# A hybrid decoder trunk on eight cores: another order of loads, window sums and first projection chunks

## The chip, the cores and the metric

The kernel runs on the eight cores of one Trainium2 chip, as one program per core. Each core works on one prompt of 2048 tokens and on 16 of the 128 sample sequences (64 tokens); nothing is exchanged between cores. The metric is the device time of one execution, in microseconds, of the slowest core. The time around the span of the slowest core, from its first to its last instruction, belongs to it.

## The reference

One layer, width 1024. Tokens are normalised (RMS), multiplied by norm_g and projected by w_in (1024 x 3072) into six parts of 512 columns: b, c, u, za, v, zb. Group A is a gated convolution of width 3, group B a causal pooling with windows of 2, 4, 8 and 16 tokens over four channel groups of 128. The joined result goes through w_out, is added to the input and normalised again.

```python
proj = jnp.einsum('bsd,de->bse', h, w_in)                  # b_g, c_g, u, z_a, v, z_b
cu = c_g * u
y_a = b_g * conv3(cu) * silu(z_a)
pooled = (windowed mean of v, windows 2/4/8/16) - v        # per channel group
y_b = einsum(pooled, pool_w[g]) * pool_scale * silu(z_b)
y   = einsum(concat(y_a, y_b), w_out);  out = rmsnorm(x + y, final_g)
```

The last two rows of cu and the last fifteen of v are outputs too, for the prompt and for the samples, whose earlier rows come in as state.

## The kernel before, in words

The 2048 tokens are worked on in four blocks (b = 0 to 3) of 512 tokens, each of four tiles of 128 (xt, gs = 0 to 15). The 64 sample tokens are tile 16, called S as a block, and ride along with block 0. Weights lie in SBUF as bf16 (w_in_bf, w_out_bf) and are cast on the way by GpSimd's transfers.

**A block.** A tile is squared and summed on ScalarE (L552), GpSimd takes the power -1/2 (rstd, L915), VectorE scales it to bf16 (L714 for tiles 0 to 3, in halves, L704 for others), TensorE transposes it (L376, L387) and the result is copied to hT, for tiles 0 to 3 half by ScalarE (L569) and half by VectorE (L720). Then come the projection chunks (project, L391 to L416): a chunk is 128 output columns for all tokens of the block, eight matmuls of 512 tokens in one of four PSUM banks pP. The order is CHUNKS (L235): v for channel groups 3, 2, 1, 0, the sample's v, zb (with the sample's), and for j = 0 to 3 the chunks u, c, za, b, each followed by its sample chunk. A chunk must wait for the reading of the chunk four places before it, which had its bank; ScalarE reads v, zb, u and za, VectorE reads c (times_c, L759) and b (in conv, L777).

**Group B.** From v_ext GpSimd forms the window sums (L955) by doubling, group 3 (window 16) in four additions, down to group 0 in one. VectorE makes the difference from them (pool_diff, L727 to L743), TensorE maps it (pool_map, L424), VectorE scales (pool_out, L749).

**Order.** Every engine runs one list in order, written out by hand, with semaphores between the lists. VectorE's list for block 0 has all four pool_diff(0, g) ahead of pool_out(0, 3) and times_c(0, 0):

```python
847             for g in GS_DOWN:
848                 pool_diff(0, g)
849             for j in range(4):
850                 pool_out(0, 3 - j, pW[:, :], (0, 3 - j))
851                 times_c(0, j)
```

ScalarE's first_tap (L630) of a j follows take_u, waits for times_c and stands before take_za. At the start TensorE runs matmuls on zeros (keep_busy, L361) between the transposes.

**Loads.** SyncE's queue carries the gain row, x tiles 0 to 3, the sample tile, the constants and the pooling state sp; when piece 6 of w_in has landed, tiles 4 and 5, when piece 7 has, tiles 6 and 7, then the final gain and the sample rows once more (xh). GpSimd's queue carries w_in in ten pieces (W_PIECES, L28: four v chunks, two pairs of zb, and one piece of four chunks for each j), pool_w between them, and the two halves of w_out behind the window sums. GpSimd issues these from the same in-order list as its rstds and sums (L966 to L987).

Of the kernel before, what the change touches and what calls it, by code (L numbers as in the profile page):

```python
# [13 lines left out]
NKC = 8  # L14
# [10 lines left out]
S = 4  # L25
NXS = 8

W_PIECES = [[(COL_V + 128 * g, 128)] for g in GS_DOWN] + [[(COL_ZB + 256, 256)], [(COL_ZB, 256)]] + [  # L28
    [(COL_U + 128 * j, 128), (COL_C + 128 * j, 128), (COL_ZA + 128 * j, 128), (COL_B + 128 * j, 128)]
    for j in range(4)]  # L30
# [62 lines left out]
def build_program():  # L93
# [24 lines left out]
    with contextlib.ExitStack() as es:  # L118
# [117 lines left out]
        for b in range(4):  # L236
            CHUNKS += [(x, "v", g) for x in GROUP[b] for g in GS_DOWN]
            CHUNKS += [(x, "zb", g) for g in GS_DOWN for x in GROUP[b]]
            for j in range(4):
                CHUNKS += [(x, kind, j) for kind in ("u", "c", "za", "b") for x in GROUP[b]]  # L240
# [25 lines left out]
        a_ev = Count(sem("a_ev"), SUBS[:9])  # L266
# [7 lines left out]
        d_ev = Count(sem("d_ev"), range(4))  # L274
# [17 lines left out]
        m_x = [sem(f"m_x{i}") for i in range(NXS)]  # L292
        m_xs = sem("m_xs")
# [22 lines left out]
        def x_landed(gs):  # L316
            return (m_xs, 16) if gs == 16 else (m_x[gs % NXS], 16 * (gs // NXS + 1))
# [34 lines left out]
        def _(t):  # L352
# [27 lines left out]
            def transposes(gs, q):  # L380
                m = rows(gs)
                pe.wait_ge(d_xs.sem, d_xs.n(gs))
                if gs == 16:
                    pe.wait_ge(d_ev.sem, d_ev.n(2))
# [4 lines left out]
                ins.then_inc(pe_tr.up(gs), 1)  # L389

            def project(b, kind, i):  # L391
# [7 lines left out]
                elif place < 2:  # L399
                    pe.wait_ge(d_g.sem, d_g.n(place))  # L400
# [4 lines left out]
                if kind == "v":  # L405
                    for gs in ([16] if b == S else range(4 * b, 4 * b + 4)):
# [3 lines left out]
                        pe.wait_ge(a_ev.sem, a_ev.n(gs))  # L410
                        if gs < 4:
                            pe.wait_ge(d_ev.sem, d_ev.n(gs))
# [22 lines left out]
            def out_matmul(b, gs, h, i):  # L435
# [8 lines left out]
                if i == 0:  # L444
                    pe.wait_ge(m_wo[h], 16)
                    before = bank_before(gs, h)
                    if before:
                        pe.wait_ge(d_th.sem, d_th.n(before))
                    else:
                        pe.wait_ge(d_ev.sem, d_ev.n(3))  # L450
# [38 lines left out]
            keep_busy(4)  # L489
            first_transposes(3)  # L490
            for g in GS_DOWN:
                project(0, "v", g)
                if g == 1:
                    transposes(16, 0)
            for g in GS_DOWN:
                project(S, "v", g)
            for g in GS_DOWN:
                project(0, "zb", g)
                project(S, "zb", g)
# [36 lines left out]
        def _(t):  # L536
# [34 lines left out]

            def evacuate(gs):
# [68 lines left out]
            first_evacuate(2)  # L641
            first_evacuate(3)
            square("x", 16)
            for g in GS_DOWN:
                take_v(0, g)
                if g == 1:
                    evacuate(16)
            for g in GS_DOWN:
                take_v(S, g)
            for g in GS_DOWN:  # L650
                take_zb(0, g)
                take_zb(S, g)
            for j in range(4):
# [40 lines left out]
        def _(t):  # L694
# [145 lines left out]
            for gs in range(3):  # L840
                first_normalise(gs + 1)
                first_evacuate(gs)
# [57 lines left out]
        def _(t):  # L900
# [9 lines left out]

            def rstd(kind, gs):
# [65 lines left out]
            t.dma_start(out=pw[:].rearrange("p g d -> p (g d)"), in_=pw_d).then_inc(m_pw, 16)  # L977
            rstd("x", 16)
# [29 lines left out]
        def _(t):  # L1008
            sp = Engine(t)

            def load_x(gs):
                if gs == 16:
                    t.dma_start(out=xt_s[0:64, :], in_=xs_d[:, :]).then_inc(m_xs, 16)
                    return
# [146 lines left out]
```

## Time and profile before

| | us |
|---|---|
| median of 3 runs | 265.79 |
| lowest, highest | 263.42, 266.36 |
| the profiled execution | 265.13 |
| its span on the slowest core (core 4) | 263.6 |
| spans of the cores | 261.7 to 263.6 |

Busy times of engines are shares of the span of that one core. TensorE is busy 247.8 us of it (94%), VectorE 165.4 us (63%), ScalarE 96.5 us, GpSimd 86.2 us. The busy share of the sixteen transfer engines is high in the first quarter of the span and low behind it.

### The profile page before, as it was taken

How to read it: one execution, taken by the hardware profiler on the slowest of the kernel's cores; microseconds unless marked ns; L12 is line 12 of the kernel's file. 1: busy time of each engine (PE TensorE's matmuls, PEld its weight loads, DVE VectorE, ACT ScalarE, POOL GpSimd, SP SyncE). 2: the span in 40 equal slices, each digit the busy share in tenths (PEclk: the TensorE clock that was granted, in tenths of full speed). 3: DMA queues.
4: the chain of work that ended last, by engine and by line, in shares of the span. 5: the costliest groups of instructions: out<-in, count | busy, mean ns of one | idle time of the engine just before them, and what ended most of it. 6: DMA issues, size and time to landing. Idle time of an engine off the chain costs nothing.

```text
span 263.6 us, 4311 instructions; the slowest of 8 cores (261.7 to 263.6 us)
## 1 busy us (share of the span) xinstructions
PE 247.8 (94%) x1322; PEld 115.5 (44%) x1348; DVE 165.4 (63%) x275; ACT 96.5 (37%) x181; POOL 86.2 (33%) x108
## 2 busy tenths in 40 slices
PE   6979979999999999999989999999999999999980
PEld 2334535555445444444434444444444444444430
DVE  1772746667895754878867447888667228656473
ACT  4553322344347544442123561442134332222141
POOL 1689872002001589200001795000013980000020
PEclk9999999999999999999999999999999999999998
DMA  6999999999940597111104960112114200000034
GB/s 157 250 185 164 170 175 182 206 192 200 187 122 3 193 348 219 42 44 40 40 0 162 254 210 15 44 46 46 31 80 160 87 0 0 0 0 3 1 159 159
DMA packets 18584, 30.14 MB, mean 114 GB/s; under 512 B 11073, under 2 KB 12353, under 8 KB 17794
## 3 DMA queue, kind: packets, MB, share of 16 engines
q1 hardware_dynamic: 16690, 21.35, 26.7%
q0 software_dynamic: 1872, 8.52, 20.1%
q8 instruction: 11, 0.18, 0.3%
q14 instruction: 11, 0.09, 0.1%
HBM read 27.05 MB, written 9.24 MB: 138 GB/s over the span
## 4 chain that ended last, share of the span: by engine, by line
PE 74%; DMA 11%; DVE 7%; issue 3%; POOL 2%; ACT 1%; DVEq 0%; SPq 0%; POOLq 0%; ACTq 0%
PE pP L414 53%; PE pP L463 10%; PE pO L463 8%; DMA w_in_bf<-w_in 8%; DMA xt<-xp 3%; DVE xsb L704 2%; PE pW L424 1%; DVE sa L777 1%; DVE A L770 1%; ACT A L630 1%; POOL w_in_bf L905 1%; DVE mix L749 1%; POOL rx L915 1%; PE pT L387 1%; PE pO L458 1%
## 5 line engine op out<-in xcount | busy, mean ns | idle before, releaser
L414 PE MATMUL pP<-hT,w_in_bf 128*128 128x512 bf16 x748 | 170.1, 379 | 3.8 <-DMA w_in_bf<-w_in 1.9
L414 PEld LDWEIGHTS pP<-hT,w_in_bf 128*128 128x128 bf16 x768 | 73.8, 98 | 89.1 <-issue 3.5
L552 ACT ACTIVATE junk<-xt 128x1025 bf16<-128x1025 f32 (+1 forms) x32 | 33.9, 1059 | 41.0 <-DVE xt L796 35.0
L915 POOL TENSOR_TENSOR rh<-ssh,neghalf 128x1 f32<-128x1 f32 x16 | 8.8, 547 | 101.2 <-ACT junk L552 100.1
L915 POOL TENSOR_TENSOR rx<-ssx,neghalf 128x1 f32<-128x1 f32 (+1 forms) x17 | 11.5, 678 | 61.6 <-ACT junk L552 61.6
L630 ACT ACTIVATE A<-cu_ext,consts_sb 128x512 f32<-128x512 f32 x16 | 11.5, 721 | 52.4 <-DVE cu_ext L759 50.0
L463 PE MATMUL pO<-w_out_bf,mix 128*128 128x512 bf16 x127 | 29.2, 379 | 1.2 <-DVE mix L781 1.1
L463 PE MATMUL pP<-w_out_bf,mix 128*128 128x512 bf16 x123 | 28.8, 379 | 0.3
L955 POOL TENSOR_TENSOR s2buf<-v_ext 128x526 f32<-128x526 f32 (+3 forms) x16 | 22.9, 1432 | 1.9
L823 DVE SCALAR_TENSOR_TENSOR xt<-xt,rh,fgb 128x1024 f32<-128x1024 f32 x15 | 20.7, 1378 | 3.6 <-POOL rh L915 3.6
L770 DVE SCALAR_TENSOR_TENSOR A<-cu_ext,consts_sb,A 128x512 f32<-128x512 f32 x16 | 12.0, 751 | 14.9 <-ACT A L630 14.9
L463 PEld LDWEIGHTS pO<-w_out_bf,mix 128*128 128x128 bf16 x128 | 12.3, 98 | 16.1 <-issue 2.0
L463 PEld LDWEIGHTS pP<-w_out_bf,mix 128*128 128x128 bf16 x128 | 12.4, 98 | 14.4
L606 ACT ACTIVATE cu_ext<-pP 128x512 f32<-128x512 f32 x16 | 9.5, 595 | 24.0 <-PE pP L414 24.0
L704 DVE SCALAR_TENSOR_TENSOR xsb<-xt,rx,gb 128x1024 bf16<-128x1024 f32 (+1 forms) x13 | 16.5, 1278 | 1.4 <-POOL rx L915 1.4
L955 POOL TENSOR_TENSOR s4buf<-s2buf 128x524 f32<-128x524 f32 (+5 forms) x15 | 16.0, 1065 | 2.1
L796 DVE TENSOR_TENSOR xt<-pP,xt 128x512 f32<-128x512 f32 x16 | 11.0, 688 | 9.0 <-PE pP L463 9.0
L796 DVE TENSOR_TENSOR xt<-pO,xt 128x512 f32<-128x512 f32 x16 | 10.6, 686 | 7.6 <-PE pO L463 7.6
L590 ACT ACTIVATE v_ext<-pP 128x512 f32<-128x512 f32 x16 | 9.5, 594 | 15.4 <-PE pP L414 15.4
L597 ACT ACTIVATE sbz<-pP 128x512 f32<-128x512 f32 x16 | 9.6, 597 | 14.7 <-PE pP L414 14.3
L759 DVE TENSOR_TENSOR cu_ext<-pP,cu_ext 128x512 f32<-128x512 f32 x16 | 11.0, 685 | 5.8 <-PE pP L414 5.7
L749 DVE SCALAR_TENSOR_TENSOR mix<-pW,consts_sb,sbz 128x512 bf16<-128x512 f32 x16 | 11.9, 746 | 3.6 <-PE pW L424 3.6
(96 smaller groups left out, 192.8 us busy)
## 6 DMA issues: line engine op xcount, KB each, us to landing
xt<-xp SPq DMA_DIRECT2D x16, 512.0 KB, 6.3
yp<-xt SPq DMA_DIRECT2D x15, 512.0 KB, 3.3
w_in_bf<-w_in POOLq DMA_DIRECT2D x4, 1024.0 KB, 28.7
w_out_bf<-w_out POOLq DMA_DIRECT2D x2, 1024.0 KB, 37.4
w_in_bf<-w_in POOLq DMA_DIRECT2D x4, 256.0 KB, 9.1
w_in_bf<-w_in POOLq DMA_DIRECT2D x2, 512.0 KB, 12.4
fgb<-fg SPq DMA_DIRECT2D x1, 512.0 KB, 32.7
yp<-xt SPq DMA_DIRECT2D x2, 256.0 KB, 3.0
```

The costliest lines, as they stand in the source:

```text
L414: ins = t.matmul(bank[:, 0:n], lhsT=w_in[:, off + kc * width:off + kc * width + 128], rhs=hT_of(b)[:, kc, 0:n], start=(kc == 0), stop=(kc ...
L463: ins = t.matmul(out_bank(gs, h)[0:m, :], lhsT=mix_of(b)[:, kc, c0:c0 + m], rhs=w_out[:, h, kc, :], start=(i == 0), stop=(i == 7))
L552: t.activation(out=junk[0:m, 0:D + 1], in_=with_eps(gs), func=AF.Square, scale=1.0 / ROOT_D, accum_out=dst[0:m, gs:gs + 1]).then_inc(a_sq. ...
L630: t.activation(out=A_of(b, j), in_=cu(b, j, 0, ntok(b)), func=AF.Copy, scale=cw[:, 3 * j:3 * j + 1]).then_inc(a_t1.up((b, j)), 1)
L704: t.scalar_tensor_tensor(out=xsb[q][0:m, :], in0=xtile(gs)[0:m, :], scalar=rx[0:m, gs:gs + 1], in1=gb[0:m, :], op0=ALU.mult, op1=ALU.mult) ...
L749: t.scalar_tensor_tensor(out=mix_of(b)[:, 4 + g, :], in0=bank, scalar=psc[:, g:g + 1], in1=sbz_of(b, g), op0=ALU.mult, op1=ALU.mult).then_ ...
L759: t.tensor_tensor(out=cu_new(b, j), in0=bank_of(c), in1=cu_new(b, j), op=ALU.mult).then_inc(d_ch.up(c), 1)
L770: t.scalar_tensor_tensor(out=A, in0=cu(b, j, u, u + n), scalar=cw[:, 3 * j + 1:3 * j + 2], in1=A, op0=ALU.mult, op1=ALU.add).then_inc(d_ow ...
L796: t.tensor_tensor(out=x, in0=out_bank(gs, h)[0:m, :], in1=x, op=ALU.add).then_inc(d_th.up((gs, h)), 1)
L823: t.scalar_tensor_tensor(out=xtile(gs)[0:m, :], in0=xtile(gs)[0:m, :], scalar=rh[0:m, gs:gs + 1], in1=fgb[0:m, :], op0=ALU.mult, op1=ALU.m ...
L915: t.tensor_tensor(out=dst[0:m, gs:gs + 1], in0=src[0:m, gs:gs + 1], in1=neghalf[0:m, :], op=ALU.pow).then_inc(done.up(gs), 1)
L955: ins = t.tensor_tensor(out=wsb[ww][:, lo:hi], in0=in0, in1=in1, op=ALU.add)
```

## The change

The v chunks of groups 3, 2 and 1 are computed in two parts, tokens 0 to 383 and 384 to 511; the first part of group 3 stands ahead of the transposes of tile 3. ScalarE copies both halves of tile 2. The weights have fourteen pieces: zb in single chunks, j = 0 and 1 in two halves (u and c, za and b). The first two are asked for as soon as the gain row has landed. The sample's transposes stand behind two zb chunks, and its v and zb chunks between the last two. Its square on ScalarE comes after take_v(0, 2). The sample tile, sp, tiles 4 to 7 and the final gain move from SyncE's queue to GpSimd's, and five requests stand between the window sums. SyncE's two waits for weights go, and xh is asked for right behind the constants. Cut, with "..." for what is left out (renamed counters of semaphores, the helper first_evacuate_2 that copies the two halves of tile 2 with 256 to 383 as columns, square("x", 6) left where it was):

```diff
-W_PIECES = [[(COL_V + 128 * g, 128)] for g in GS_DOWN] + [[(COL_ZB + 256, 256)], [(COL_ZB, 256)]] + [
+W_PIECES = [[(COL_V + 128 * g, 128)] for g in GS_DOWN] + [[(COL_ZB + 128 * g, 128)] for g in GS_DOWN] + [
+    [(a + 128 * j, 128), (b + 128 * j, 128)] for j in range(2) for a, b in ((COL_U, COL_C), (COL_ZA, COL_B))] + [
     [(COL_U + 128 * j, 128), (COL_C + 128 * j, 128), (COL_ZA + 128 * j, 128), (COL_B + 128 * j, 128)]
-    for j in range(4)]
+    for j in range(2, 4)]
...
-            CHUNKS += [(x, "v", g) for x in GROUP[b] for g in GS_DOWN]
-            CHUNKS += [(x, "zb", g) for g in GS_DOWN for x in GROUP[b]]
+            CHUNKS += [(b, "v", g) for g in GS_DOWN]
+            for g in GS_DOWN:
+                CHUNKS += [(b, "zb", g)]
+                if b == 0 and g < 2:
+                    CHUNKS += [(S, kind, x) for x in (2 * g + 1, 2 * g) for kind in ("v", "zb")]
...
+            def project_first(i, lo, hi):
+
+                c = (0, "v", i)
+                bank = pP[PLACE[c]]
+                if PLACE[c] < 2:
+                    pe.wait_ge(d_g.sem, d_g.n(PLACE[c]))
+                for gs in range(lo // 128, hi // 128):
+                    evacuated(gs)
+                piece, off, width = W_TABLE[COLS["v"] + 128 * i]
+                pe.wait_ge(m_w[piece], 16)
+                for kc in range(NKC):
+                    ins = t.matmul(bank[:, lo:hi], lhsT=w_in[:, off + kc * width:off + kc * width + 128],
+                                   rhs=hT[0][:, kc, lo:hi], start=(kc == 0), stop=(kc == NKC - 1))
+                if hi == 512:
+                    ins.then_inc(pe_ch.up(c), 1)
...
             keep_busy(4)
+            project_first(3, 0, 384)
             first_transposes(3)
-            for g in GS_DOWN:
-                project(0, "v", g)
-                if g == 1:
-                    transposes(16, 0)
-            for g in GS_DOWN:
-                project(S, "v", g)
-            for g in GS_DOWN:
+            project_first(2, 0, 384)
+            project_first(1, 0, 384)
+            for g in (3, 2, 1):
+                project_first(g, 384, 512)
+            project_first(0, 0, 512)
+            project(0, "zb", 3)
+            project(0, "zb", 2)
+            transposes(16, 0)
+            for g in (1, 0):
                 project(0, "zb", g)
-                project(S, "zb", g)
+                for x in (2 * g + 1, 2 * g):
+                    project(S, "v", x)
+                    project(S, "zb", x)
...
             first_evacuate(1)
-            first_evacuate(2)
+            first_evacuate_2()
             first_evacuate(3)
+            take_v(0, 3)
+            take_v(0, 2)
             square("x", 16)
-            for g in GS_DOWN:
-                take_v(0, g)
-                if g == 1:
-                    evacuate(16)
-            for g in GS_DOWN:
-                take_v(S, g)
-            for g in GS_DOWN:
+            take_v(0, 1)
+            take_v(0, 0)
+            take_zb(0, 3)
+            take_zb(0, 2)
+            evacuate(16)
+            for g in (1, 0):
                 take_zb(0, g)
-                take_zb(S, g)
+                for x in (2 * g + 1, 2 * g):
+                    take_v(S, x)
+                    take_zb(S, x)
...
+                if j == 3:
+                    square("x", 5)
                 take_za(0, j)
                 take_za(S, j)
                 if j == 2:
                     square("x", 4)
-                    square("x", 5)
...
-            for gs in range(3):
-                first_normalise(gs + 1)
-                first_evacuate(gs)
+            first_normalise(1)
+            first_evacuate(0)
+            first_normalise(2)
+            first_evacuate(1)
+            first_normalise(3)
             first_evacuate(3)
...
+            def load_x(gs):
+                t.dma_start(out=xt[gs][:, :], in_=xp[gs * 128:(gs + 1) * 128, :]).then_inc(m_xq[gs - 4], 16)
...
+            pool.wait_ge(m_g, 16)
+            w_piece(0)
+            w_piece(1)
             rstd("x", 0)
-            w_piece(0)
+            w_piece(2)
             rstd("x", 1)
-            w_piece(1)
+            w_piece(3)
+            w_piece(4)
             rstd("x", 2)
-            w_piece(2)
-            w_piece(3)
+            t.dma_start(out=xt_s[0:64, :], in_=xs_d[:, :]).then_inc(m_xs, 16)
+            w_piece(5)
             rstd("x", 3)
-            w_piece(4)
-            w_piece(5)
             w_piece(6)
-            t.dma_start(out=pw[:].rearrange("p g d -> p (g d)"), in_=pw_d).then_inc(m_pw, 16)
-            rstd("x", 16)
             w_piece(7)
             w_piece(8)
             w_piece(9)
-            for g in GS_DOWN:
-                window_sums(0, g)
+            t.dma_start(out=pw[:].rearrange("p g d -> p (g d)"), in_=pw_d).then_inc(m_pw, 16)
+            t.dma_start(out=v_ext_s[:, :, 0:240], in_=sp_d).then_inc(m_sp, 16)
+            w_piece(10)
+            w_piece(11)
+            rstd("x", 16)
+            window_sums(0, 3)
+            w_piece(12)
+            window_sums(0, 2)
+            w_piece(13)
+            load_x(4)
+            window_sums(0, 1)
+            load_x(5)
+            load_x(6)
+            window_sums(0, 0)
             w_out_half(0)
+            load_x(7)
             w_out_half(1)
+            t.dma_start(out=fgb[:], in_=fg_d).then_inc(m_fg, 16)
...
-            for gs in (0, 1, 2, 3, 16):
+            for gs in range(4):
                 load_x(gs)
             t.dma_start(out=consts[:], in_=const_d).then_inc(m_const, 16)
-            t.dma_start(out=v_ext_s[:, :, 0:240], in_=sp_d).then_inc(m_sp, 16)
-            sp.wait_ge(m_w[6], 16)
-            load_x(4)
-            load_x(5)
-            sp.wait_ge(m_w[7], 16)
-            load_x(6)
-            load_x(7)
-            t.dma_start(out=fgb[:], in_=fg_d).then_inc(m_fg, 16)
             load_sample_halves()
```

## Rows read from the trace of the kernel before

**Rows 1.** The spans of the cores: us, mean granted TensorE clock.
```profile
core 4: 263.6 us, clock 0.996
```

**Rows 2.** The page: busy time of TensorE; transfer engines in 40 slices, tenths.
```profile
PE 247.8 (94%) x1322; PEld 115.5 (44%) x1348; DVE 165.4 (63%) x275; ACT 96.5 (37%) x181; POOL 86.2 (33%) x108
...
DMA  6999999999940597111104960112114200000034
```

**Rows 3.** Timeline, TensorE: start, length, engine, line, out<-in, count [idle before, releaser].
```profile
4.23 3.78 PE L358 MATMUL pP<-hT,ones_row 1*128 1x512 f32 x4
...
17.58 3.40 PE L414 MATMUL pP<-hT,w_in_bf 128*128 128x512 bf16 x15 [0.89 <-DVE hT L720]
...
25.49 1.40 PE L414 MATMUL pP<-hT_s,w_in_bf 128*128 128x64 bf16 x32
...
36.02 1.89 PE L414 MATMUL pP<-hT,w_in_bf 128*128 128x512 bf16 x8 [1.30 <-DMA w_in_bf<-w_in]
...
42.12 1.89 PE L414 MATMUL pP<-hT,w_in_bf 128*128 128x512 bf16 x8
```

**Rows 4.** Timeline, ScalarE: square of tile 3, a copy of tile 2.
```profile
12.46 1.06 ACT L552 ACTIVATE junk<-xt 128x1025 bf16<-128x1025 f32 x1 [0.55 <-DMA xt<-xp]
...
14.18 0.60 ACT L569 ACTIVATE hT<-pT 128x512 bf16<-128x512 bf16 x1
```

**Rows 5.** Timeline, GpSimd: requests for weights, first and last sum of the prompt.
```profile
6.89 0.73 POOL L905 DMA_DIRECT2D w_in_bf<-w_in  x1
...
14.60 1.64 POOL L905 DMA_DIRECT2D w_in_bf<-w_in  x3
...
18.43 1.65 POOL L905 DMA_DIRECT2D w_in_bf<-w_in  x3
20.15 1.06 POOL L955 TENSOR_TENSOR s2buf<-v_ext 128x526 f32<-128x526 f32 x1
...
32.16 1.55 POOL L955 TENSOR_TENSOR s2buf<-v_ext 128x512 f32<-128x512 f32 x1
```

**Rows 6.** Timeline, VectorE: last copy of tile 3; pool_diff(0,0), pool_out(0,3), times_c(0,0).
```profile
16.79 0.42 DVE L720 COPY hT<-pO 128x512 bf16<-128x512 bf16 x1 [0.30 <-PE pO L376]
...
34.20 0.69 DVE L727 SCALAR_TENSOR_TENSOR pooled<-s2buf,v_ext 128x512 bf16<-128x512 f32 x1
...
35.53 0.17 DVE L743 COPY v_ext<-v_ext 128x15 f32<-128x15 f32 x1
38.55 0.75 DVE L749 SCALAR_TENSOR_TENSOR mix<-pW,consts_sb,sbz 128x512 bf16<-128x512 f32 x1 [2.85 <-PE pW L424]
40.26 0.69 DVE L759 TENSOR_TENSOR cu_ext<-pP,cu_ext 128x512 f32<-128x512 f32 x1 [0.97 <-PE pP L414]
```

**Rows 7.** Landings after the request: x tiles 2 and 3; weight pieces 4 and 5.
```profile
L1017 SPq DMA_DIRECT2D xt<-xp x2: 432/432/432, 2.3 to 2.8; - x2
...
DMA to landing us min/median/max: 7.8/8.7/9.5
...
DMA to landing us min/median/max: 11.1/12.4/13.6
```

**Rows 8.** Transfer queues at 6 to 8, 10 to 12, 12 to 14 us: packets, MB, share.
```profile
q1 hardware_dynamic: 83, 0.30, 57.1%
...
q1 hardware_dynamic: 281, 0.51, 91.9%
...
q0 software_dynamic: 102, 0.20, 70.4%
q1 hardware_dynamic: 193, 0.18, 35.9%
```

**Rows 9.** TensorE's start on cores 0 and 1; core 0's engines, then granted clock, 18 to 20.
```profile
17.99 7.03 PE L414 MATMUL pP<-hT,w_in_bf 128*128 128x512 bf16 x24 [1.93 <-DMA w_in_bf<-w_in]
...
18.00:20.00 2.00, 2.00 (x6) 0.76 (x7) 1.50 (x2) 0.00 (x0) 1.45 (x3) 0.54 1.04 157
...
18.65 5.34 PE L414 MATMUL pP<-hT,w_in_bf 128*128 128x512 bf16 x24 [0.68 <-DVE hT L720]
```

**Rows 10.** Landing of w_out's first half after its request at 33.7; TensorE's first use.
```profile
DMA to landing us min/median/max: 33.5/33.5/33.5
...
68.24 3.62 PE L463 MATMUL pO<-w_out_bf,mix 128*128 128x512 bf16 x16
```

More of the change, by code:

```diff
@@ L265, in build_program @@
         a_sq = Count(sem("a_sq"), SQ)
-        a_ev = Count(sem("a_ev"), SUBS[:9])
+        a_ev = Count(sem("a_ev"), [0, 1, (2, 0)] + SUBS[2:9])
         a_ch = Count(sem("a_ch"), [c for c in CHUNKS if c[1] in ("v", "zb", "u", "za")])
@@ L273, in build_program @@
         d_xs = Count(sem("d_xs"), HALVES + list(range(8, 16)))
-        d_ev = Count(sem("d_ev"), range(4))
+        d_ev = Count(sem("d_ev"), [0, 1, 3])
         d_ch = Count(sem("d_ch"), [c for c in CHUNKS if c[1] in ("c", "b")])
@@ L292, in build_program @@
         m_x = [sem(f"m_x{i}") for i in range(NXS)]
+        m_xq = [sem(f"m_xq{i}") for i in range(4, 8)]
         m_xs = sem("m_xs")
@@ L316, in x_landed @@
         def x_landed(gs):
-            return (m_xs, 16) if gs == 16 else (m_x[gs % NXS], 16 * (gs // NXS + 1))
+            if gs == 16:
+                return m_xs, 16
+            if gs in range(4, 8):
+                return m_xq[gs - 4], 16
+            return m_x[gs % NXS], 32 if gs in range(8, 12) else 16
         def out_bank(gs, h):
@@ L382, in transposes @@
                 pe.wait_ge(d_xs.sem, d_xs.n(gs))
-                if gs == 16:
-                    pe.wait_ge(d_ev.sem, d_ev.n(2))
                 pe.wait_ge(a_ev.sem, a_ev.n(gs) - 1)
@@ L389, in transposes, with evacuated @@
                 ins.then_inc(pe_tr.up(gs), 1)
+            def evacuated(gs):
+                pe.wait_ge(a_ev.sem, a_ev.n(gs))
+                if gs in (0, 1, 3):
+                    pe.wait_ge(d_ev.sem, d_ev.n(gs))
+            def project_first(i, lo, hi):
[12 more added lines that the diff above has]
+                    ins.then_inc(pe_ch.up(c), 1)
             def project(b, kind, i):
@@ L398, in project @@
                     pe.wait_ge(evac(was).sem, evac(was).n(was))
-                elif place < 2:
-                    pe.wait_ge(d_g.sem, d_g.n(place))
                 if kind == "v" and i < 2 and b in (1, 2, 3):
@@ L409, in project @@
                             continue
-                        pe.wait_ge(a_ev.sem, a_ev.n(gs))
-                        if gs < 4:
-                            pe.wait_ge(d_ev.sem, d_ev.n(gs))
+                        evacuated(gs)
                 for kc in range(NKC):
@@ L449, in out_matmul @@
                     else:
+                        pe.wait_ge(a_ev.sem, a_ev.n(3))
                         pe.wait_ge(d_ev.sem, d_ev.n(3))
@@ L570, in first_evacuate, with first_evacuate_2 @@
                              func=AF.Copy).then_inc(a_ev.up(gs), 1)
+            def first_evacuate_2():
+                for h in range(2):
+                    act.wait_ge(pe_tr.sem, pe_tr.n((2, h)))
+                    t.activation(out=hT[0][:, 4 * h:4 * h + 4, 256:384], in_=first_bank(2, h),
+                                 func=AF.Copy).then_inc(a_ev.up((2, 0) if h == 0 else 2), 1)
             def evacuate(gs):
@@ L1011, in load_x @@
             def load_x(gs):
-                if gs == 16:
-                    t.dma_start(out=xt_s[0:64, :], in_=xs_d[:, :]).then_inc(m_xs, 16)
-                    return
                 if gs >= NXS:
```

## The prediction

> **What bounds the kernel now.** I read the spans of the cores first: the profiled core 4 is the slowest with 263.6 us [rows 1]. The page gives TensorE 94% of the span, and the transfer engines are full from about 7 us to 73 us [rows 2]. So TensorE is the bound, and what can be won or lost is time in which it has nothing to do. Its timeline puts that at the front: the first projection begins at 17.58 us, and behind it come waits for weights, the last and largest 1.30 us before the u chunk at 36.02 [rows 3]. After that the pieces of block 0 follow each other without a wait. Three chains feed them, and the change touches all three: x tile 3 through ScalarE and VectorE, the transfers, and GpSimd's window sums. The sums have slack today, and its size is the main thing to see. The last sum of the prompt is done at 32.16 + 1.55 = 33.7 us [rows 5]. VectorE's in-order list then holds pool_diff(0,0), pool_out(0,3) and times_c(0,0). VectorE is through the first at 35.7 us and then idles for TensorE, 2.85 us before pool_out and 0.97 us before times_c [rows 6]. times_c empties the bank that the b chunk of j = 0 writes, and that chunk begins at 42.12 us [rows 3].
>
> **The start of the projections.** Today it needs both halves of tile 3. After the change the first 384 columns need tiles 0 to 2 only, but ScalarE copies both halves of tile 2, behind square(x, 3) and the copy of tile 1. With tile 3 landing as now, 2.8 + 9.5 = 12.3 us [rows 7], the square starts at 12.46 and takes 1.06, so the copy of tile 1 starts at 13.52, the two new ones at 14.18 and (0.66 later, the same spacing) 14.84, ending at 15.44 [rows 4]. From the end of today's last copy, 16.79 + 0.42 [rows 6], to the first projection is 0.37 us, so the start, S, is 15.8 us, 1.8 earlier, and it now hangs on tile 3's landing plus 3.4 us.
>
> **Weights asked for earlier.** Piece 0 is asked for today at 6.9 us, piece 1 behind rstd(x, 1) [rows 5]. Now they wait for the gain row, which is there before its matmul at 4.23 us [rows 3], so they leave at 4.2 us or before, the second 0.6 to 0.7 later. That ends before rstd(x, 0), which ran just ahead of the request at 6.9, so it is not held up. Today the queue of the x tiles is alone until 12 us, filling 92% of the engines, and the weights' packets first appear at 12 [rows 8], 5 us after the request. With the same 5 us they appear at 9.2, in the middle of tiles 2 and 3. A 1.05 MB request takes 28.8 - 25.7 = 3.1 us: the first two of the three asked for from 14.60 us on, 0.57 apart [rows 5], landed after 11.1 and 13.6 us [rows 7]. So pieces 0 and 1 together are 3.1 us of the engines. Tile 3 is late by 0 us (they start behind it) to 3.1 us (all before it). I take 1.6, the middle, since 43% of the engines stood idle from 6 to 8 us [rows 8], which gives some of it back. Then S is 17.4 us. The Trainium skill (DMA: Bandwidth & Descriptors, Queues, rings and completion order) says that an engine takes turns between queues, a whole packet from each; by that both pieces would go in between the tiles, which is the 3.1 end, S 18.9, and another 1.5 us in the sum. The row of both queues served side by side from 12 us on agrees with the turns, and none here shows their size; this end is part of the forecast's range and has about a third of its chance.
>
> **The v chunks.** 24 matmuls more, at the 0.056 us of the 128-column transposes where a quarter of a 512-column one is 0.054: under 0.1 us, nothing. From S: three chunks of 384 columns (1.30 each), tile 3's transposes 0.45, three of 128 columns (0.45 each), v0 and zb3 and zb2 at 1.73 each, sample transposes 0.33, two zb chunks with four sample chunks each (1.73 + 1.45, the latter being 32 small matmuls in [rows 3]). Then at j = 0 u, c and za with their sample chunks (2.09 each) and the pool map 0.22. The b chunk could begin at S + 24.05, that is 41.45, already 0.7 before today's. The waits for weights are gone in this, since u and c are now a piece of their own, half of the one waited for until 36.02.
>
> **The sample square and the sums.** This is what I believe decides. rstd(x, 16) stands ahead of the first window sum on GpSimd, and its square now stands on ScalarE behind take_v(0,3) and take_v(0,2). The chunk v3 is whole at S + 1.3 + 0.45 + 2.6 + 0.45 = S + 4.8. Two copies (0.60, then 0.5 apart), the square with its read-out 1.15 and an rstd of 0.56 with hand-offs [rows 4] put the first sum at S + 7.8 = 25.2, against 20.15 today: 5.05 later. GpSimd is past its eight requests from piece 6 on (0.56 each) by S + 3.3, so they are covered by that wait. Within the sums it now issues five requests (pieces 12 and 13, x tiles 4, 5, 6). Three in a row cost 1.65 today [rows 5], so 5 x 0.56 = 2.8 us; nothing covers them, as the sums are one in-order list. The last sum ends at 33.7 + 5.05 + 2.8 = 41.6. Then pool_diff(0,0) with its small operations 1.6, pool_out 0.75, times_c 0.69, hand-offs 0.2 [rows 6], and the b chunk begins at 44.8. Behind the wait times_c stands all of conv(0,0), and ScalarE's first_tap(0,0) with take_za(0,0) waits for times_c too; their work is some 5.8 us in a period of 8.06, so they catch up and no second stall follows. Against 42.12 today: **+2.7 us**.
>
> **The clock.** TensorE idles 3.3 us there. On core 0 it idled 1.93 us after a thin stretch, and the granted clock of the next two microseconds was 0.54, a mean between the levels 1.2 and 2.4 GHz; its 24 matmuls took 7.03 us where core 1, after 0.68 us, took 5.34 [rows 9]. The idle 1.30 us before 36.02 on core 4 cost nothing, as its chunk took the usual 1.89 [rows 3]. I put one such fall at **+1.7 us** (ends 0 and 3.4, a second one being possible at S); 3.3 us is beyond the row that fell.
>
> **The rest, at nothing.** x tiles 4 to 7 and the final gain through GpSimd's queue: covered, as tile 4 is first read near 59 us. xh, 0.26 MB, now goes at the start, under 1 us of the engines, behind the x tiles. square(x, 5) before take_za(0,3): 1.25 us, where DVE's product needs take_za only at 68.35 and it would be ready at 68.2. The first half of w_out lands today at 33.7 + 33.5 = 67.2, needed at 68.24 [rows 10]; TensorE comes later than that, so the margin holds. If the front did gain, this would stop it near 2 us.
>
> **Sum.** The profiled execution took 265.13 us: its span of 263.6 and 1.5 around it; it lies 0.7 below the median 265.79. 265.13 + 2.7 + 1.7 = 269.5 us.
>
> **Rivals.** *The sums bind, x is not late.* S 15.8, last sum 33.7 + 3.45 + 2.8 = 40.0, b chunk 43.2: +1.1, so 266.2, or 267.9 with a clock fall. For it: the engines' idle share before 8 us and x tiles first in line. Against: weights asked for 2.7 us earlier and more must be fetched at some time. *The front gains.* One mechanism: the requests among the sums cost GpSimd's list nothing. The last sum then ends at 37.2, the b chunk begins at 40.4: -1.7, 263.4 us. It decides as soon as the last sum ends before 38.9 us. Against it is that the sums and rstds today begin only when the requests ahead of them have ended. *GpSimd is held at its requests.* Today eleven are asked for by 20 us, then it would be fifteen; if each of the five among the sums waits for a place, a landing of 1.6 to 3.1 us instead of 0.56, that is +5 to +12 on the sums, 275 us or more. No row shows such a wait.
>
> **Numbers.** Forecast 0.50, first rival 0.32, the gain 0.10, held requests 0.08. 80% lie between 265.8 (first rival, a little under its sum) and 272.7 (tile 3 late by 3.1 us and two clock falls: 265.13 + 4.2 + 3.4). The likeliest case alone: 267.8 to 272.7. 1% is about what a measurement of this kernel can tell from no change, 2.66 us. Slower by more: the forecast without its lowest end and the held requests, 0.54. Within: the first rival, that low end and half of the gain, 0.41. Faster: 0.05.
>
> **What would show it.** Right: on VectorE an idle stretch before pool_diff(0,0), released by GpSimd's s2buf, and TensorE waiting before the b chunk of j = 0 for cu_ext of VectorE; GpSimd's first sum near 25 us; tile 3 landing at 13.5 to 15.4 us; no wait for w_in anywhere. Wrong: the last sum done before 38.9 us, or tile 3 landing by 12.5 us with the clock at 1.00 from 40 to 50 us. The whole falls if TensorE passes that b chunk before 42.1 us, or if it waits longer for transfers past 60 us than today.

## The result: 1.85% slower, and the profile after

The changed kernel takes 269.78 us (median of 4 runs, 269.07 to 270.25) against 265.55 us of the kernel before in the same session: a ratio of 1.0185, 95% interval 1.0154 to 1.0215. The forecast was 269.5 us. The profiled execution took 270.25 us; its slowest core is now core 1. Here and below, executions in which the cores of a die ran at a much lower clock (289 us and more) are left out of the times and ratios.

First the spans and the granted clock of the cores; the clock is lower than the 0.996 of [rows 1] on all of them; nearest to it is core 7, the only one whose clock did not fall behind the wait shown below.

```profile
core 0: 265.2 us, clock 0.988
core 1: 268.5 us, clock 0.981
...
core 4: 267.5 us, clock 0.983
...
core 7: 265.3 us, clock 0.994
```

The timeline of TensorE on core 4, the core whose rows stand ahead of the prediction (start, length, engine, line, operation, count, idle before and its releaser). It answers to [rows 3].

```profile
17.22 1.46 PE L415 MATMUL pP<-hT,w_in_bf 128*128 128x384 bf16 x8 [1.31 <-ACT hT L607]
...
24.63 3.62 PE L439 MATMUL pP<-hT,w_in_bf 128*128 128x512 bf16 x16
...
44.51 3.57 PE L439 MATMUL pP<-hT,w_in_bf 128*128 128x512 bf16 x8 [3.78 <-DVE cu_ext_s L801]
```

The last of these rows is the b chunk of j = 0. It begins at 44.51 us instead of 42.12, behind an idle time of 3.78 us that VectorE's times_c ends (of the small sample chunk, which follows the large one on the same list). And its eight matmuls take 3.57 us instead of 1.89. Both waits for weights are gone. Why times_c is late is on the timelines of the same core, GpSimd's first and VectorE's second; they answer to [rows 5, 6].

```profile
25.25 0.56 POOL L962 TENSOR_TENSOR rx<-ssx,neghalf 64x1 f32<-64x1 f32 x1 [4.56 <-ACT junk L583]
25.79 1.05 POOL L1002 TENSOR_TENSOR s2buf<-v_ext 128x526 f32<-128x526 f32 x1
26.99 1.86 POOL L1002 TENSOR_TENSOR s4buf<-s2buf 128x524 f32<-128x524 f32 x1
...
35.52 0.57 POOL L949 DMA_DIRECT2D w_in_bf<-w_in  x1
36.08 0.54 POOL L956 DMA_DIRECT2D xt<-xp  x1
...
39.95 1.05 POOL L1002 TENSOR_TENSOR s2buf<-v_ext 128x512 f32<-128x512 f32 x1
```

```profile
25.91 2.01 DVE L746 SCALAR_TENSOR_TENSOR xsb<-xt,rx,gb 64x1024 bf16<-64x1024 f32 x1 [6.26 <-POOL rx L962]
...
39.80 1.23 DVE L778 TENSOR_TENSOR tmpfix<-s4buf,invcnt 128x3 f32<-128x3 f32 x1
...
41.51 0.69 DVE L769 SCALAR_TENSOR_TENSOR pooled<-s2buf,v_ext 128x512 bf16<-128x512 f32 x1
...
43.02 0.75 DVE L791 SCALAR_TENSOR_TENSOR mix<-pW,consts_sb,sbz 128x512 bf16<-128x512 f32 x1
43.68 0.68 DVE L801 TENSOR_TENSOR cu_ext<-pP,cu_ext 128x512 f32<-128x512 f32 x1
```

GpSimd idles 4.56 us for the sample's square, begins the sums at 25.79 us (20.15 before) and ends the last at 41.00 (33.71 before). On VectorE pool_diff(0,0), pool_out(0,3) and times_c(0,0) now stand shoulder to shoulder, where [rows 6] had 2.85 and 0.97 us of idle time between them.

There is no idle time in front of pool_diff(0,0) either. It begins 0.5 us behind the last sum on all eight cores, and 0.49 us behind it in the kernel before (34.20 and 33.71). Between the two stand the small operations of group 1 on VectorE. The first of them, tmpfix at 39.80 us, takes 1.23 us where its counterpart for group 0 takes 0.16, and it ends at 41.03, 0.03 us behind the last sum. So the wait for the sum shows here as a long busy time of a tiny operation, not as an idle time with a releaser.

### The profile page after: what moved, and what is told of

Its sections match the earlier page's. It is cut to its first block, busy times and chain, and to the rows that moved or that the text cites. A ratio compares the mean times of both kernels' runs of the same rounds, so it can differ in the third digit from the quotient of the medians.

```text
span 268.5 us, 4391 instructions; the slowest of 8 cores (265.2 to 268.5 us)
## 1 busy us (share of the span) xinstructions
PE 252.7 (94%) x1372; PEld 118.4 (44%) x1372; DVE 167.5 (62%) x274; ACT 96.4 (36%) x182; POOL 91.1 (34%) x119
## 4 chain that ended last, share of the span: by engine, by line
PE 74%; DVE 9%; DMA 5%; issue 4%; POOL 3%; ACT 2%; DVEq 1%; SPq 1%; POOLq 0%; ACTq 0%
PE pP L439 51%; PE pP L489 10%; PE pO L489 8%; DMA xt<-xp 5%; PE pP L415 2%; DVE xsb L746 2%; POOL s4buf L1002 1%; PE pW L449 1%; DVE sa L819 1%; DVE tmpfix L778 1%; DVE cu_ext L801 1%; DVE A L812 1%; POOL s2buf L1002 1%; ACT A L668 1%; POOL s8buf L1002 1%
## 5 line engine op out<-in xcount | busy, mean ns | idle before, releaser
L439 PE MATMUL pP<-hT,w_in_bf 128*128 128x512 bf16 x736 | 166.0, 382 | 3.0 <-DVE cu_ext_s L801 3.0
L439 PEld LDWEIGHTS pP<-hT,w_in_bf 128*128 128x128 bf16 x736 | 71.3, 98 | 87.2 <-issue 5.0
L962 POOL TENSOR_TENSOR rx<-ssx,neghalf 128x1 f32<-128x1 f32 (+1 forms) x17 | 9.8, 582 | 62.4 <-ACT junk L583 62.4
L865 DVE SCALAR_TENSOR_TENSOR xt<-xt,rh,fgb 128x1024 f32<-128x1024 f32 x15 | 20.7, 1378 | 3.6 <-POOL rh L962 3.6
L1002 POOL TENSOR_TENSOR s2buf<-v_ext 128x526 f32<-128x526 f32 (+3 forms) x16 | 21.5, 1345 | 1.4
L746 DVE SCALAR_TENSOR_TENSOR xsb<-xt,rx,gb 128x1024 bf16<-128x1024 f32 (+1 forms) x13 | 17.3, 1335 | 6.3 <-POOL rx L962 6.3
L1002 POOL TENSOR_TENSOR s4buf<-s2buf 128x524 f32<-128x524 f32 (+5 forms) x15 | 17.2, 1145 | 2.2
L635 ACT ACTIVATE sbz<-pP 128x512 f32<-128x512 f32 x16 | 9.5, 597 | 14.4 <-PE pP L439 14.1
L819 DVE TENSOR_TENSOR sa<-pP,sa 128x512 f32<-128x512 f32 x16 | 11.0, 687 | 3.8 <-PE pP L439 3.8
```

The costliest lines, as they stand in the source:

```text
L439: ins = t.matmul(bank[:, 0:n], lhsT=w_in[:, off + kc * width:off + kc * width + 128], rhs=hT_of(b)[:, kc, 0:n], start=(kc == 0), stop=(kc ...
L746: t.scalar_tensor_tensor(out=xsb[q][0:m, :], in0=xtile(gs)[0:m, :], scalar=rx[0:m, gs:gs + 1], in1=gb[0:m, :], op0=ALU.mult, op1=ALU.mult) ...
L819: t.tensor_tensor(out=sa_of(b, j), in0=bank_of(c), in1=sa_of(b, j), op=ALU.mult).then_inc(d_ch.up(c), 1)
L865: t.scalar_tensor_tensor(out=xtile(gs)[0:m, :], in0=xtile(gs)[0:m, :], scalar=rh[0:m, gs:gs + 1], in1=fgb[0:m, :], op0=ALU.mult, op1=ALU.m ...
L962: t.tensor_tensor(out=dst[0:m, gs:gs + 1], in0=src[0:m, gs:gs + 1], in1=neghalf[0:m, :], op=ALU.pow).then_inc(done.up(gs), 1)
L1002: ins = t.tensor_tensor(out=wsb[ww][:, lo:hi], in0=in0, in1=in1, op=ALU.add)
```

## The experiments

The theory: times_c(0,0) is held in VectorE's list behind pool_diff(0,0), which comes only behind GpSimd's last sum; that makes TensorE wait, and its clock falls. The rivals: that the wait is only the first sign of a late front and transfers would stop TensorE next; that the requests among the sums are what matters; that the clock costs nothing on the path. Ratios are to the kernel before, with their 95% intervals.

**e1_diff_order**, the changed kernel with

```diff
-            for g in GS_DOWN:
-                pool_diff(0, g)
+            pool_diff(0, 3)
+            pool_diff(0, 2)
             for j in range(4):
...
                 conv(S, j)
+                if j < 2:
+                    pool_diff(0, 1 - j)
```

> The changed kernel with two of the four pool_diff(0, g) moved in VectorE's list: groups 3 and 2 stay ahead of pool_out(0,3), group 1 comes behind conv(S,0), group 0 behind conv(S,1). GpSimd's list, requests and sums are untouched. My theory (times_c(0,0) is held behind pool_diff(0,0), which waits for the last sum): TensorE's wait before the b chunk of j = 0 (2.95 to 3.9 us) goes, and with it the fall of the clock behind it (1.7 us); time 264.9 us, 4.9 below the changed kernel. Rival (the wait is only the first sign of a late front; transfers or GpSimd stop TensorE next): a wait for w_in or w_out takes its place and the time stays above 268 us.

Measured: ratio 0.9998 (0.9967 to 1.0028), median 265.06 us. Against 1.0185 the reordering gives back 1.9%, 4.9 us, as forecast. TensorE on core 4 of this run:

```profile
16.91 1.46 PE L415 MATMUL pP<-hT,w_in_bf 128*128 128x384 bf16 x8 [1.41 <-ACT hT L607]
...
40.04 0.40 PE L439 MATMUL pP<-hT_s,w_in_bf 128*128 128x64 bf16 x8
40.27 1.89 PE L439 MATMUL pP<-hT,w_in_bf 128*128 128x512 bf16 x8
...
66.79 3.61 PE L489 MATMUL pO<-w_out_bf,mix 128*128 128x512 bf16 x15 [0.22 <-DMA w_out_bf<-w_out]
```

The b chunk of j = 0 at 40.27 follows on its predecessors, 1.85 us earlier than in the kernel before; nothing waits until the first half of w_out, for which four cores wait 0.2 to 0.7 us. So, with the loads and sums as changed, the whole loss hung on the order of one list. The rival is right in so far as w_out is the next thing that is late, but at a tenth of the price.

**e10_before_order**, the same reordering in the kernel before (pool_diff(0, 1) behind the chunks of j = 0, pool_diff(0, 0) behind those of j = 1).

> The kernel before with the reordering of VectorE's list from e1_diff_order alone. My theory (in the kernel before the sums have 5.2 us of slack, so the four pool_diffs hold nothing up): no difference, 264.8 us, ratio 0.998 to 1.002. Rival (that order is faster in itself, and the gain of e1_diff_order over the changed kernel is not the wait on the sums): 263 us or less.

Measured: 1.0005 (0.9977 to 1.0032). The order is worth nothing by itself; it matters only where the sums are late.

**e5_before_sums_late**, the kernel before with (scr is a new buffer that nothing reads)

```diff
             w_piece(9)
+            pool.wait_ge(d_g.sem, d_g.n(1))
+            for _ in range(7):
+                t.tensor_tensor(out=scr[:, :], in0=gb[:, 0:512], in1=gb[:, 512:1024], op=ALU.add).then_inc(p_own.up(), 1)
+                pool.wait_ge(p_own.sem, p_own.n)
             for g in GS_DOWN:
                 window_sums(0, g)
```

> The kernel before with seven additions of 128 x 512 on GpSimd into a buffer that nothing reads, put ahead of its first window sum (some 1.15 us each with the hand-off, 8.0 us); no load, no request and no other engine's list is changed. My theory (the kernel before has 5.2 us of slack between its last sum, 33.7 us, and the point 38.9 us from which VectorE's list holds up TensorE): the last sum ends near 41.7, TensorE waits some 2.8 us before the b chunk of j = 0, and the clock falls behind it on most cores: 267.9 us without the fall, 269.5 with it, against 265.0. Rival (the late sums matter only together with the changed loads): 265 us, no wait there.

Measured: 1.0302 (1.0261 to 1.0344), 8.0 us, from two executions; I expected 2.9 without a fall of the clock and 4.5 with one. The slowest core, 7, shows most of the difference: the additions took 9.7 us instead of 8.0 (GpSimd first and TensorE under it), and behind the b chunk the fall cost 2.0 us, as it takes 32.2 us from there to the transposes of tile 4 where the kernel before takes 30.2 on core 4.

```profile
19.80 9.74 POOL L985 TENSOR_TENSOR scr<-gb 128x512 f32<-128x512 f32 x7
29.75 1.06 POOL L956 TENSOR_TENSOR s2buf<-v_ext 128x526 f32<-128x526 f32 x1 [0.20 <-POOL scr L985]
...
41.76 1.55 POOL L956 TENSOR_TENSOR s2buf<-v_ext 128x512 f32<-128x512 f32 x1
```

```profile
46.80 3.57 PE L415 MATMUL pP<-hT,w_in_bf 128*128 128x512 bf16 x8 [5.62 <-DVE cu_ext_s L760]
```

The last sum ends at 43.31, the b chunk begins 3.5 us later. It is the same distance as in the changed kernel (41.00 and 44.51), with none of the changed loads. The rule "last sum plus 3.5 us, if that is later than the chunk before" thus holds in both; I had put the distance at 3.2. The remaining 1.3 us of the 8.0 are not accounted for.

**e2_requests_behind**, the changed kernel with

```diff
             window_sums(0, 3)
-            w_piece(12)
             window_sums(0, 2)
+            window_sums(0, 1)
+            window_sums(0, 0)
+            w_piece(12)
             w_piece(13)
             load_x(4)
-            window_sums(0, 1)
             load_x(5)
             load_x(6)
-            window_sums(0, 0)
```

> The changed kernel with the five requests between the window sums (pieces 12 and 13, x tiles 4, 5, 6) moved behind the last sum. My theory (each holds GpSimd's list for 0.56 us): the last sum ends 2.8 us earlier, TensorE's wait before that b chunk shrinks from 3.3 to about 0.5 to 1 us, too short for the clock to fall; time 265.6 us, 4.2 below the changed kernel. Rival (the five are needed where they stand, as the weights of j = 2 are late without them): the wait shrinks as well, but one for w_in of 1 us or more comes before j = 2, and the time is 267 us or more.

Measured: 1.0152 (1.0095 to 1.0209), under 1 us better than the changed kernel, and the intervals overlap: a miss. No wait for w_in came, so it isn't the rival either. GpSimd's timeline of core 4 and, in the second fence, VectorE's:

```profile
29.43 1.27 POOL L1002 TENSOR_TENSOR s16buf<-s8buf 128x512 f32<-128x512 f32 x1
30.85 1.56 POOL L1002 TENSOR_TENSOR s2buf<-v_ext 128x518 f32<-128x518 f32 x1
...
34.96 1.55 POOL L1002 TENSOR_TENSOR s2buf<-v_ext 128x514 f32<-128x514 f32 x1
...
37.85 1.55 POOL L1002 TENSOR_TENSOR s2buf<-v_ext 128x512 f32<-128x512 f32 x1
```

```profile
30.82 0.69 DVE L769 SCALAR_TENSOR_TENSOR pooled<-s16buf,v_ext 128x512 bf16<-128x512 f32 x1 [2.65 <-POOL s16buf L1002]
...
34.92 0.69 DVE L769 SCALAR_TENSOR_TENSOR pooled<-s8buf,v_ext 128x512 bf16<-128x512 f32 x1 [1.25 <-POOL s8buf L1002]
```

Each first addition of a sum begins within 0.04 us of the pool_diff that the sum before has released, and takes 1.55 us instead of 1.05. In the changed kernel a request stands between the two, pool_diff runs beside it, and the addition takes 1.05 to 1.15. From the first to the last sum it is 15.2 us in the changed kernel, 14.4 here and 13.6 in the kernel before. So five requests cost not 2.8 us but 0.85: most of each is paid back by the clash that it avoids. TensorE's wait shrinks only to 2.1 to 3.0 us, and on six of the eight cores the clock still falls. The Trainium skill (SBUF — State Buffer, Who interferes with whom) says that a GpSimd operation and a VectorE one with two inputs in SBUF exclude each other, the later waiting for the earlier; the rows agree in direction (0.5 us for a pool_diff of 0.69).

**e11_sum_first**, the changed kernel with

```diff
-            rstd("x", 16)
             window_sums(0, 3)
+            rstd("x", 16)
             w_piece(12)
```

> The changed kernel with the first window sum ahead of rstd(x, 16) on GpSimd. My theory (the sample's square and rstd ahead of the sums delay them): the first sum begins 2.9 us earlier, the last ends some 3 us earlier, TensorE's wait before the b chunk of j = 0 goes, and in its place it waits about 1.5 us for the sample's transposes; the b chunk begins 1.7 us earlier against the first projection, and the clock no longer falls behind it: 266.0 us. Rival (the requests among the sums are what matters, the start is not): less than 1 us below the changed kernel's 269.8, the wait before the b chunk stays.

Measured: 1.0149 (1.011 to 1.0188), barely better, and the intervals overlap. The mechanism moved in part as said. Its slowest core, 4, GpSimd, then TensorE:

```profile
24.03 1.06 POOL L1002 TENSOR_TENSOR s2buf<-v_ext 128x526 f32<-128x526 f32 x1 [2.38 <-ACT v_ext L628]
25.24 1.05 POOL L1002 TENSOR_TENSOR s4buf<-s2buf 128x524 f32<-128x524 f32 x1
```

```profile
18.18 1.46 PE L415 MATMUL pP<-hT,w_in_bf 128*128 128x384 bf16 x8 [2.19 <-ACT hT L607]
...
32.30 0.58 PE L394 MATMUL pT<-ident_bf,xsb 64*128 64x64 bf16 x8 [3.09 <-DVE xsb L746]
```

The first sum begins 5.85 us after the first projection (8.57 in the changed kernel), but the last ends only 1.55 us earlier against it (22.2 and 23.8), half of what I expected. No core waits before the b chunk, and all wait 3.1 us for the sample's transposes instead, twice what I expected; the clock falls there now on six cores. The square and rstd of the sample do hold up the sums by 2.7 us, but the two orders only pass the wait from one reader to the other.

**e3_fill**, the changed kernel with 14 more matmuls, whose product nobody reads (in the kernel they stand in a helper, L508):

```diff
+                    if j == 0 and kind == "b":
+                        for _ in range(14):
+                            t.matmul(pO[0][:, :], lhsT=w_in[:, 0:128], rhs=hT[0][:, 0, :], start=True, stop=True)
                     project(0, kind, j)
```

> The changed kernel with 14 matmuls of 512 columns into a bank that is free then (3.0 us, their result is never read) put ahead of the b chunk of j = 0, in the stretch in which TensorE waits. My theory (the fall of the clock behind the wait costs 1.7 us beyond the wait itself): the b chunk begins when it did, and the clock stays at its upper level behind it; time 268.1 us, 1.7 below the changed kernel. Rival (the granted clock is a symptom and costs nothing on the path): the time stays at 269.8 us.

Measured: 1.0085 (1.0051 to 1.012), 2.6 us below the changed kernel. TensorE on core 4:

```profile
16.92 1.46 PE L415 MATMUL pP<-hT,w_in_bf 128*128 128x384 bf16 x8 [0.97 <-ACT hT L613]
...
40.27 3.19 PE L508 MATMUL pO<-hT,w_in_bf 128*128 128x512 bf16 x14
43.80 1.89 PE L439 MATMUL pP<-hT,w_in_bf 128*128 128x512 bf16 x7 [0.35 <-DVE cu_ext_s L807]
```

The b chunk begins 26.9 us after the first projection (27.3 in the changed kernel), so the useful work waits as before, but it then runs at full pace. From its start to the transposes of tile 4 all cores need 30.2 us in this run. In the changed kernel it is 30.2 on core 7, where the clock didn't fall, 31.7 to 31.9 on five cores and 32.8 and 33.1 on two. The fall costs 1.6 us once, and 2.6 to 2.9 where it lasts. That the kernel gains more than the single price fits the two cores that fell for longer, as the slowest core decides; no run takes this apart.

**e4_before_early**, the kernel before with

```diff
+            pool.wait_ge(m_g, 16)
+            w_piece(0)
+            w_piece(1)
             rstd("x", 0)
-            w_piece(0)
             rstd("x", 1)
-            w_piece(1)
```

> The kernel before with one part of the change alone: pieces 0 and 1 of w_in asked for when the gain row has landed. My theory (their packets come in between those of x tiles 2 and 3): the square of tile 3 begins 1.0 to 2.0 us later on the mean of the cores (12.7 us in the kernel before, 14.2 in the changed one), the first projection as much later, and the waits for weights behind it, 0.6 and 1.3 us, go or shrink; time 265.5 to 266.7 us against 265.5 of the kernel before. Rival (earlier requests are plain gain): tile 3 is on time and the time falls to 263.6 us.

Measured: 1.0071 (1.0046 to 1.0097), 1.9 us slower. The square of tile 3 begins at 14.61 us on the mean of the cores (12.71 before). The first projection begins at 18.3 to 20.6 us on the cores instead of 17.35 to 18.65, the waits for weights are gone, and on six cores the clock falls at the front. The early requests alone are a loss; why is on the transfer queues of core 4 of the changed kernel, which asks for its pieces at the same point, from 8 to 10 us (packets, MB, share of the 16 engines): the weights' packets (q0) run beside those of the x tiles (q1). From 6 to 8 us q1 is alone, and in the kernel before it is alone to 12 us.

```profile
q1 hardware_dynamic: 146, 0.52, 71.3%
q0 software_dynamic: 38, 0.08, 28.2%
```

**e6_order_fill**, e1_diff_order with more idle matmuls ahead of project_first(3, 0, 384):

```diff
-            keep_busy(4)
+            keep_busy(9)
```

> The kernel of e1_diff_order with nine instead of four matmuls on zeros ahead of the first projection part (1.1 us more). My theory (in e1 the slowest core is one that starts late, and whose clock falls at the first projection): no core's granted clock falls at the start, the cores lie within 2 us of each other, and the time is 263.4 us, 1.3 below e1_diff_order. Rival (the fillers stand in the way where tile 3 is early, or the fall costs nothing on the path): 264.7 us or more.

Measured: 0.9964 (0.9943 to 0.9985), 263.52 us: as expected, though the interval overlaps that of e1 (0.9967 to 1.0028). In e1 the slowest core, 7 with 263.2 us, idled before its first projection and ran at half the clock behind it (TensorE's timeline of that core in e1, then the same core by stretches, the granted clock ahead of the transfers' share and GB/s).

```profile
17.95 1.56 PE L415 MATMUL pP<-hT,w_in_bf 128*128 128x384 bf16 x8 [2.34 <-ACT hT L607]
```

```profile
18.00:20.00 2.00, 2.00 (x15) 1.42 (x16) 0.47 (x1) 0.00 (x0) 2.00 (x5) 0.80 0.99 170
20.00:22.00 2.00, 2.00 (x10) 1.04 (x8) 0.42 (x1) 0.60 (x1) 1.41 (x3) 0.50 1.05 196
```

In e6 this core is at 1.00 from 14 to 24 us and ends at 260.0 us; but its tile 3 was early in that execution (its square at 13.25 us, 15.09 in e1). The fairer match is e6's cores 3 and 5, with squares at 15.43 and 15.07 us: they idle 1.59 and 1.23 us before their first projection and stay at 1.00. All eight cores lie between 260.0 and 261.8.

**e7_order_late_w**, e1_diff_order with pieces 0 to 4 asked for later, about where the kernel before does:

```diff
             pool.wait_ge(m_g, 16)
+            rstd("x", 0)
             w_piece(0)
-            w_piece(1)
-            rstd("x", 0)
-            w_piece(2)
             rstd("x", 1)
+            w_piece(1)
+            w_piece(2)
+            rstd("x", 2)
             w_piece(3)
             w_piece(4)
-            rstd("x", 2)
```

> The kernel of e1_diff_order with pieces 0 to 4 of w_in asked for as in the kernel before: piece 0 behind rstd(x, 0), pieces 1 and 2 behind rstd(x, 1), 3 and 4 behind rstd(x, 2). My theory (the early packets push x tile 3 back by 1.5 us): its square begins near 12.7 us on the mean of the cores instead of 14.1, and the first projection near 16.5, now with small waits for weights as piece 0 lands near 16.6; time 264.3 us, level with e1_diff_order (264.7) or a little under it. Rival (the early requests are what makes e1 as fast as it is): waits for w_in of more than 1 us in the v chunks and 266 us or more.

Measured: 0.9951 (0.9929 to 0.9972), 263.4 us, 0.5% below e1. The square of tile 3 is back at 12.44 us on the mean, TensorE waits at most 0.52 us for w_in, and no core's clock falls at the start. Together with e4 this says of the early requests that they buy nothing here.

**e8_order_one_w**, e6_order_fill with piece 0 alone asked for at the gain row:

```diff
             w_piece(0)
-            w_piece(1)
             rstd("x", 0)
-            w_piece(2)
+            w_piece(1)
             rstd("x", 1)
+            w_piece(2)
```

> The kernel of e6_order_fill with piece 0 alone asked for at the gain row, piece 1 behind rstd(x, 0) and piece 2 behind rstd(x, 1). My theory (each piece ahead of tile 3 costs it its own share of the 1.5 us): the square of tile 3 begins near 13.4 us on the mean of the cores, no wait for w_in follows, and the time is 262.8 us. Rival (piece 1 comes too late for its chunk, 1.7 us behind the first): a wait for w_in of 0.5 us or more at the second part, and 263.5 us or more.

Measured: 0.9949 (0.993 to 0.9967), 263.09 us. The time is near the forecast, the reason is not: the square of tile 3 begins at 13.99 us, as late as with two pieces early (14.08 in e6). So the delay of tile 3 does not seem to go by the piece. One profile of each kernel stands behind this, but the groups lie apart: the seven kernels with two pieces at the gain row have the mean of the square between 13.90 and 14.67 us, the six with none there between 12.14 and 13.24. No wait for w_in came.

**e9_wout_first**, e7_order_late_w with

```diff
-            load_x(6)
             window_sums(0, 0)
             w_out_half(0)
+            load_x(6)
             load_x(7)
```

> The kernel of e7_order_late_w with the first half of w_out asked for behind the last sum as before, but ahead of x tile 6 instead of behind it. My theory (with the front some 2.5 us earlier, the next thing that is late is w_out's first half, 0.2 to 0.6 us on half of the cores): its landing is 1.5 to 2 us earlier, that wait goes, and the time is 263.0 us, 0.3 to 0.4 below e7_order_late_w. Rival (other cores set the time, or tile 6 is then late for its square): no difference, or slower by 0.5 us.

Measured: 0.996 (0.9935 to 0.9985), 264.64 us. The wait for w_out, 0.25 to 0.58 us on three cores of e7, is gone from all cores, and the time isn't better than e7's: a miss. In this profile two cores wait 1.2 us for w_in and others up to 1.4 us for the scaled sample, so the run says only that the wait for w_out was not what set the end.

**e12_sample_later**, e9_wout_first with the sample's transposes on TensorE, and ScalarE's copy of them, one zb chunk later:

```diff
-            transposes(16, 0)
...
+                if g == 1:
+                    transposes(16, 0)
```

> The kernel of e9_wout_first with the sample's transposes on TensorE behind the zb chunk of group 1 instead of ahead of it (1.7 us later), and ScalarE's copy of them behind take_zb(0, 1). My theory (on all cores of e9 but one or two TensorE waits 0.3 to 1.4 us for the sample's scaled tile, and this wait is on the path): the wait goes, and the ratio to the kernel before is 0.992 to 0.994. Rival (what sets the slowest core is the landing of tiles and weights at the start, and the transfers give the rest back): 0.995 or more, with a wait for w_in or w_out in its place.

Measured: 0.997 (0.9944 to 0.9996), 264.43 us. The wait for the scaled sample went, and 0.99 us for ScalarE's copy of the transposes came in its place on all cores: a miss too, the wait was only moved to the next reader.

Five versions have an interval below 1, all by less than 1%: e8 (263.09 us, ratio 0.9949) and e7 (263.4 us, 0.9951) lead, then come e9, e6 and e12. Their intervals overlap, so no order among them is shown.

## Why the prediction was right, and where it missed

The first rival, that tile 3 is not late, is refuted by the mean of 14.16 us for its square (12.71 before). The gain of the front is what e6 to e8 show without the wait on the sums: 0.4 to 0.5%, where I had priced it at 1.7 us. GpSimd was not held at its requests: with fifteen asked for by 20.7 us, the five among the sums took 0.54 to 0.60 us each. Of the signs of being right, four came: the first sum near 25 us, TensorE's wait for cu_ext, tile 3 in its range on core 4, and no wait for w_in on any core. The fifth, an idle stretch of VectorE before pool_diff(0,0) that s2buf releases, came on none.

Step by step, on core 4:

- **Start of the projections.** Forecast 17.4 us, measured 17.22. Tile 3 landed 1.9 us later there, 1.45 on the mean, against 1.6 taken. The end of the range, 3.1 us, which the forecast took for both pieces going in ahead of the tiles' last packets, was reached on no core; the largest delay, core against core, was 2.5.
- **Start of the sums.** 25.2 forecast, 25.79 measured. The square waited 0.54 us for the sample's tile, which lands 10.9 us after its request now; that wait wasn't in the sum.
- **Five requests among the sums.** This term was mis-sized: 2.8 us forecast, with the reason that nothing covers them. From first to last sum the list grew by 1.65 us, of which e2 gives 0.85 to the requests; the rest is the s4buf of group 3, 1.86 us instead of 1.06, beside the sample's normalisation, whose own time grew from 1.27 to 2.01.
- **From the last sum to the b chunk.** 3.2 forecast, 3.5 measured, on all cores. The 1.6 us for pool_diff(0,0) and its small operations were counted from the end of the last sum, but it begins 0.5 us behind it, as it does in [rows 5, 6]. The last sum ended at 41.0 (41.6 forecast), the chunk began at 44.51 (44.8): +2.4 us against +2.7. The misses in the start of the sums and in the requests had opposite signs.
- **The clock.** One fall was put at 1.7 us. It fell on seven of eight cores; 1.6 us on most, up to 2.9 on two, and on core 1 also at the first projection. Seen by core 4 alone the fall cost 2.65 us. Core 1, the slowest, had both falls and the latest b chunk, 46.62 us. The changed kernel's core 1 by stretches (busy time of each engine, then the granted clock, the transfers' share and GB/s):

```profile
18.00:20.00 2.00, 1.65 (x8) 0.95 (x9) 0.87 (x2) 0.10 (x1) 2.00 (x5) 0.77 1.13 207
...
46.00:48.00 2.00, 1.38 (x4) 0.57 (x5) 1.15 (x3) 1.38 (x4) 1.56 (x4) 0.60 1.08 172
48.00:50.00 2.00, 2.00 (x10) 0.69 (x9) 0.95 (x2) 0.17 (x2) 1.71 (x3) 0.55 0.92 156
```

- **What I left out.** Which core is slowest. The sum took core 4 for the whole; core 4 ended at 267.5, 1.0 below core 1. And part of the loss was given back later.

The balance of core 4: the b chunk is 2.4 us later and the fall costs 2.65, so the transposes of tile 4 begin 5.0 us later (77.34 and 72.30). Its span grew by only 3.9. Of the 1.1 us given back, 0.33 lie in block 1, where TensorE waits 0.78 us at 137.76 instead of 1.11; the rest was not traced. Core 1 stands 1.0 above core 4, which makes the 4.9 us by which the slowest span grew; the medians are 4.2 apart.

The path was right, and both terms had the right sign and order of size. That 269.5 lies within 0.3 us of the median is luck in part. The sums grew by 1.15 us less than priced (the requests by 1.95 less, with a clash of 0.8 that had no term), and the clock on core 4 was priced about 1 us too low. Core 1 and what was given back, about 1 us each with opposite signs, stood in no term.

## What to carry to other kernels

When operations are moved within one engine's list, read the first reader of what it makes and everything queued behind that reader: here the sums had some 5 us of slack, the last ended 7.3 us later, and an unrelated operation on VectorE paid. Reordering the reader's list was worth more here than any move of the loads. Behind a wait of TensorE of 3 to 4 us the fall of the clock cost another 1.6 us on most cores of this kernel; idle matmuls in the wait took that part back and left the order as it was.

## What the runs showed of the hardware

- **The first packets of a request on GpSimd's queue came some 5 to 6 us after it,** in both kernels on core 4: asked for at 6.9 us, seen at 12; asked for at 3.0, first seen between 8.5 and 9. An earlier request moved the packets by nearly as much and into the x tiles.
- **The length of an idle time doesn't settle whether the clock falls.** Before the first projection it fell after 2.18 us (changed kernel, core 1), 2.34 (e1, core 7) and 2.02 (e2, core 5), and stayed after 2.78 (e2, core 1) and 2.10 (changed kernel, core 7). Before the b chunk it fell after 2.95 to 3.89 us on seven cores and stayed on core 7 after 3.09. In e2 the same again before the b chunk: it fell on core 5 after 2.10 and stayed on core 0 after 3.00. What decides between them is open.
- **GpSimd's requests run beside VectorE at little cost where its additions don't:** an addition that starts with a pool_diff takes 1.55 us, one behind a request 1.05 to 1.15. The cost falls on VectorE too: tmpfix of a few elements takes 0.16 us with no addition beside it, 0.82 or 1.23 to 1.25 beside one, and ends within 0.04 us of the addition's end.
- **Why one early piece delays tile 3 as much as two** (13.99 and 14.08 us) isn't settled; no run took it apart.
